# Decoder step on one NeuronCore: order of squares and weight splits, and the first wait, in the w_ffn_out stage

## The edit

Two edits, no instruction of compute more or less. First, the one wait of TensorE for all 22 low activation parts goes; instead tile 0 waits, at the first matmul of each slice k, until low part k is there (the form that the first tiles of w_o and w_ffn_in already have). Second, ScalarE squares tile n before it splits the pieces of tile n + 2.

```diff
             for n in range(2 * FT):
                 tile_split(T_FI + n, x_hi, x_lo, None if n else KT)
-            pe.wait_ge(a_lo, 2 * KT + FT)
             for n in range(KT):
-                tile_split(T_FO + n, h_hi, h_lo)
+                tile_split(T_FO + n, h_hi, h_lo, None if n else 2 * KT)
                 if n:
                     token_square_sum(n - 1)
                     to_tokens(0, [n - 1])
...
             split_hi(act, T_FO + 1)
             load_logs()
             for n in range(KT):
+                square(KT + n, sq2, READ_COUNT[T_FO + n])
                 if n + 2 < KT:
                     split_hi(act, T_FO + n + 2)
-                square(KT + n, sq2, READ_COUNT[T_FO + n])
```

## The computation

```python
def ffn_block(h, norm_w, w_in, w_out):
    gt, up = jnp.split(rmsnorm(h, norm_w) @ w_in, 2, axis=-1)
    return h + (jax.nn.silu(gt) * up) @ w_out
...
y_prompt = rmsnorm(hp[:, N_META:], norm_final)
y_sample = rmsnorm(hs, norm_final)
```

## Baseline

| | us |
|---|---|
| three runs | 1526.03, 1530.24, 1532.61 |
| median | 1530.24 |
| profiled execution, first to last instruction | 1525.1 |
| TensorE busy in it | 1399.6 (92%) |
| w_ffn_out stage, from the end of w_ffn_in to the last tile's last pair | 1370.6 to 1512.9 |

### Its profile

How to read it: one execution, slowest core, us unless ns; L and a number is a source line. 1 busy time by engine, 2 the same in 40 slices (tenths; PEclk the granted TensorE clock), 3 DMA queues, 4 the chain that set the end, 5 groups by cost and what they waited for, 6 DMA issues and landing times.

```text
span 1525.1 us, 28089 instructions
## 1 busy us (share of the span) xinstructions
PE 1399.6 (92%) x10714; PEld 1271.0 (83%) x10714; DVE 786.8 (52%) x2958; ACT 511.4 (34%) x780; POOL 155.9 (10%) x259
## 2 busy tenths in 40 slices
PE   5998979899999798878897999998989999999998
PEld 3997966688998688766675788898989999999998
DVE  4588749867889778654244322343252332332222
ACT  3432355537834322222123342223232322322212
POOL 1000002213310533211310000000000000000000
PEclk9999999999999788978898999998999999999999
DMA  9359846554532423339799999742223323322222
GB/s 321 104 189 312 285 165 189 174 165 132 161 100 65 128 57 122 114 105 326 265 334 331 346 341 319 261 135 60 82 60 95 98 86 95 97 85 86 77 80 78
DMA packets 254475, 252.58 MB, mean 166 GB/s; under 512 B 22433, under 2 KB 215083, under 8 KB 254309
## 3 DMA queue, kind: packets, MB, share of 16 engines
q1 hardware_dynamic: 254341, 250.79, 51.7%
HBM read 235.66 MB, written 15.29 MB: 165 GB/s over the span
## 4 chain that ended last, share of the span: by engine, by line
PE 68%; DVE 8%; issue 7%; DMA 6%; ACT 4%; POOL 4%; SPq 3%; POOLq 0%; ACTq 0%; DVEq 0%
PE ps L1048 53%; PE ps L1077 4%; DVE wring L2138 2%; DMA wring<-in_w_ffn_out 2%; PE ps L1350 1%; POOL R L2692 1%; SPq L730 1%; DVE kring L2138 1%; DMA wring<-in_w_in 1%; DMA kring<-in_cache_v 1%; DMA vring<-in_cache_v 1%; DMA R<-in_state_rec 1%; PE ps L1089 1%; PE ps L1466 1%; PE ps L1333 1%
## 5 line engine op out<-in xcount | busy, mean ns | idle before, releaser
L1048 PE MATMUL ps<-obT_split,wring_split 128*128 128x268 f32 (+2 forms) x1296 | 264.6, 286 | 0.0
L591 DVE TENSOR_TENSOR wring_split<-wring,vring_split 128x1024 fp32r<-128x1024 f32 (+1 forms) x92 | 110.5, 1201 | 235.8 <-ACT vring_split L585 235.4
L1048 PE MATMUL ps<-obT_split,qv_split 128*128 128x260 f32 (+2 forms) x1040 | 218.7, 292 | 3.6 <-DVE wring_split L591 2.1
L1048 PEld LDWEIGHTS ps<-obT_split,wring_split 128*128 128x128 f32 (+1 forms) x1296 | 201.7, 189 | 0.6
L1048 PE MATMUL ps<-xn_split,vring_split 128*128 128x260 f32 (+1 forms) x960 | 194.7, 284 | 4.8 <-DVE obT_split L605 4.7
L1048 PE MATMUL ps<-obT_split,vring_split 128*128 128x260 f32 (+1 forms) x960 | 197.7, 287 | 0.9 <-issue 0.9
L1048 PE MATMUL ps<-xn_split,qv_split 128*128 128x260 f32 (+2 forms) x912 | 186.6, 286 | 0.0
L1048 PEld LDWEIGHTS ps<-obT_split,qv_split 128*128 128x128 f32 (+1 forms) x1040 | 161.8, 190 | 29.1 <-issue 26.6
L1636 ACT ACTIVATE R<-ps 128x520 f32<-128x520 f32 (+1 forms) x86 | 52.4, 609 | 359.2 <-PE ps L1048 359.2
L591 DVE TENSOR_TENSOR wring_split<-wring,qv_split 128x1024 fp32r<-128x1024 f32 (+1 forms) x73 | 90.9, 1246 | 145.6 <-ACT qv_split L585 145.6
L1048 PEld LDWEIGHTS ps<-xn_split,vring_split 128*128 128x128 f32 x960 | 148.9, 190 | 6.0 <-issue 4.2
(11 more groups left out here) (395 smaller groups left out, 2171.5 us busy)
## 6 DMA issues: line engine op xcount, KB each, us to landing
wring<-in_w_in SPq DMA_DIRECT2D x72, 512.0 KB, 5.4
kring<-in_cache_k SPq DMA_DIRECT2D x64, 512.0 KB, 5.0
vring<-in_cache_v SPq DMA_DIRECT2D x64, 512.0 KB, 5.8
kring<-in_cache_v SPq DMA_DIRECT2D x64, 512.0 KB, 5.6
wring<-in_w_ffn_in SPq DMA_DIRECT2D x44, 512.0 KB, 3.8
vring<-in_cache_k SPq DMA_DIRECT2D x24, 512.0 KB, 5.4
R<-in_cache_k SPq DMA_DIRECT2D x24, 512.0 KB, 6.5
wring<-in_cache_k SPq DMA_DIRECT2D x16, 512.0 KB, 4.1
```

The source lines that it names most:

```text
L591: nc.vector.tensor_tensor(fr(w_part(wlo[:, p % RING, :], p)), w_part(wring[:, p % RING, :], p), w_part(w_high(p), p), ALU.subtract).then_i ...
L1048: last = mm(ps[0:m, 2 * (t % 2) + i, 0:n], fr(w), fr(x[k][:, a + i * n:a + i * n + n]), start=(k == 0 and w is w_h and x is hi), stop=(k = ...
```

## A guess before measuring

TensorE, busy for 92% of the span, was taken to bound the kernel. Start 4.54 us plus boundaries 4.22 us gave 8.76 us off 1530.24, so 1521.5 us, range 1517.3 to 1526 us.

## Timing with the edit

Run time went down by 0.59%.

| | before | after |
|---|---|---|
| median of the first comparison, us | 1530.14 (5 runs) | 1520.59 (5 runs, 1518.18 to 1521.89) |
| ratio, 95% interval | | 0.9941 (0.9927 to 0.9954) |
| profiled execution, span, us | 1525.1 | 1518.1 |
| last pair of w_ffn_in to last pair of tile 7, us | 142.31 | 133.49 |

The change is faster by 0.6%; the forecast was 1521.5 us. It leaves out what happens ahead of the stage, and so compares single executions far better than the span does: four profiles of the changed kernel, two of them with additions that proved free, show 133.49 or 133.50 us at spans from 1512.8 to 1518.2 us.

A forecast was written before the change was run, and what follows sets the result against it.

The forecast's parts named there:

- The idle time at the start: Ahead of tile 0 of w_ffn_out, TensorE's wait for VectorE's last low part goes: 2.87 us.
- its cover: At tile 0's start, the Silu ends 0.45 us before TensorE comes, so its expected loss is 0.
- The clock: In tile 0, the fall to 1.2 GHz after the idle stretch goes too: 1.67 us.
- The new waits: In tile 0, 21 waits at slices 1 to 21 cost 0; as a rival up to 2.3 us, chance 0.05.
- the other end: In tile 0, the upper figure for the cost of the 21 added waits: 0.11 us each, 2.3 us together.
- The boundaries: Behind tiles 1 to 6, squaring first cuts each boundary to 1.34 us, from 12.26 us together: 4.22 us gained.
- The held splits: On ScalarE, the splits for tile n + 2 now stand behind the square of tile n: cost 0.
- the cover of 2 us: On ScalarE behind tile 1, 2 us of weight transfer hide the square ahead of the splits; another 11 us lie behind.
- The sum: On TensorE's path, 4.54 us at the stage's start plus 4.22 us at the boundaries: 8.76 us gained.
- the 5.1 us between the span and the median: For the whole kernel, the runs' median lies 5.1 us above the profiled span, a difference carried over to the forecast.
- The slower rival: Behind tiles 1 to 6 the clock falls to 1.2 GHz, 1.67 us each, 10.0 us together: 1531.5 us, chance 0.02.

The follow-up runs named there:

- the filled gap: The kernel before with 24 matmuls, whose result nobody reads, put in the gap ahead of tile 0: 1529.4 us, ratio 1.0013.
- the four copies: The changed kernel with four ScalarE copies between the square and the splits, for tiles 0 to 5: 133.50 us from last pair of w_ffn_in to last of tile 7.
- the two comparisons: The changed kernel against the kernel before, measured twice: first 1520.59 us, ratio 0.9941; once more on one chip 1520.76 us, ratio 0.9953.

## Looking back

### Why the prediction was right, step by step

- **The idle time at the start**, 2.87 us: 3.11 fell to 0.24, 2.87. The Silu is indeed what releases tile 0 next; its cover was 0.65 us in the execution after (it ended at 1371.78, TensorE came at 1372.43), 0.45 by the rows of before. When the Silu was made late, TensorE waited for it.
- **The clock**, 1.67 us: tile 0 fell from 17.47 to 15.80. That idle time was the cause is shown by the filled gap.
- **The new waits**, 0: shown by 154 more of them. The pair spacing in w_o was the right row, and the other end, 0.11 us each, was far too wide.
- **The boundaries**, 4.22 us: 12.26 fell to 6 x 1.33 = 7.98, 4.28. The list of waits counts seven for squares; the seventh, behind tile 7, is not one that the change touches, and it stays at 0.29 us. The sum rightly left it out.
- **The held splits**, 0, with the cover of 2 us (1.91 measured) or without it: shown by the four copies.
- **The sum**, 8.76 us on the stretch: 8.82.

Two steps were less good. The span was to be near 1516 and was 1518.1: the sum took it that the rest of an execution stays the same, while the place where the stage starts moves by some microseconds from one execution to the next. And the 5.1 us between the span and the median, which I carried over as if it belonged to the program, did not: in every run that has both numbers the time is 1.65 to 1.95 us above the span (1519.84 against 1518.1), so the profiled execution of before was a quick one. The gain was not touched by that, since it was taken from the median. That the time came within 0.9 us of the forecast is in part luck: the two comparisons give 9.55 and 7.76 us by the medians, on either side of the 8.8 that the stage shows.

The slower rival had a chance of 0.02 and did not come, for the reason given: no boundary of before had shown it. But the mechanism exists: it came behind one boundary with a wait of 0.99 us and behind all six with 1.33 to 1.43 us, while the waits of before were 0.39 to 0.63 us. So the old order stood close to it; with the new order no boundary of any profile shows a wait or a fall. Whether some executions of before pay for such falls, which would be a further gain, stays open: the one profile of before shows none.

### What to carry to other kernels

A wait of the busiest engine can cost more than its idle time, when the clock falls behind it: read the length of the tile behind it, not only the gap. Where several things must be ready, wait for each at its first use; satisfied waits ahead of matmuls were free here. In a hand-written list put what someone waits for ahead of what merely waits for a transfer, and count how much room lies behind the thing that is pushed back.

### What the runs showed of the hardware that I had not expected

Idle time alone did not tell whether the clock falls. TensorE stood still for 1.51 us between dense pairs and the clock stayed at 1.00; it stood still for 0.99 us, followed by ten one-column sums and a transpose, and the clock fell to 0.50 (1.2 GHz). Each was seen once. At the boundaries the waits of 0.35 to 0.67 us, with the same sums behind them, brought no fall in any profile, and 1.33 to 1.43 us brought one each time, six of six, at 1.3 to 1.6 us a fall. Filling 2.9 us of waiting with matmuls whose result nobody needs kept the clock up and saved 1.64 us in the tile behind.
